# Two operand sums at the gate entry, made by GpSimd around its first weight split in place of VectorE

## The diff under test

GpSimd makes t3 for the row pairs 2 and 3, with the same three operations as VectorE did: one sum before its first weight split of the gates, one behind it. Before the first it waits for the fourth activation of branch D. VectorE no longer makes these two sums; ScalarE takes their high parts by GpSimd's counter. The order of the high parts on ScalarE is the same.

```diff
-MADE = [(5, 0), (6, 0), (5, 1), (6, 1), (5, 2), (6, 2), (5, 3), (6, 3), (7, 0), (7, 1), (7, 2), (7, 3), (4, 0), (4, 3)]
-MADE_POOL = [(4, 1), (4, 2)]
-HI_OF = MADE[:8] + MADE_POOL + MADE[8:]
+MADE = [(5, 0), (6, 0), (5, 1), (6, 1), (5, 2), (6, 2), (5, 3), (6, 3), (7, 0), (7, 1), (4, 0), (4, 3)]
+MADE_POOL = [(4, 1), (4, 2), (7, 2), (7, 3)]
+HI_OF = MADE[:8] + MADE_POOL[:2] + MADE[8:10] + MADE_POOL[2:] + MADE[10:]
...
-        for p in ORDER_IN:
+
+        def gate_t3(j):
+
+            x = h_quarters(j)
+            t3, part = g_opnd_f[7][:, j, 1, :], g_opnd_f[7][:, j, 0, :]
+            add(t3, x["hi", 0, 1], x["hi", 1, 1], ALU.subtract)
+            chain.link(add(part, x["lo", 0, 1], x["lo", 1, 1], ALU.subtract))
+            add(t3, t3, part, ALU.add).then_inc(g_t_pool, 1)
+
+        pool.wait_ge(dn_out, CT)
+        gate_t3(2)
+        gate_lo(0, 1)
+        gate_t3(3)
+        for p in ORDER_IN[1:]:
             gate_lo(0, p)
...
         gate_sum(0, 5)
-        gate_t3(2)
-        gate_t3(3)
         gate_p6(0)
```

## The computation

```python
h = rmsnorm(x, P['norm_mix_g'][l])
z = h @ w_in
a_u, b_h, b_b, b_c, c_uv, d_in, g_in = jnp.split(z, SPLIT_POINTS, axis=-1)
...
gates = jax.nn.sigmoid(g_in.reshape(Bn, L, N_BRANCH, D_MODEL) + b_gate)
merged = jnp.sum(gates * proj, axis=2)
```

## The kernel as it stood

| what | before |
|---|---|
| time, median of 3 runs | 2120.98 us (2120.12 to 2121.36) |
| span of the profiled execution | 2118.0 us |
| TensorE busy, share of the span | 2085.7 us, 98% |
| VectorE busy | 1402.8 us, 66% |
| GpSimd busy | 863.9 us, 41% |
| ScalarE busy | 641.5 us, 30% |
| gate products on summed operands: idle time of TensorE before them | 3.7 us |
| gate products on h itself: idle time of TensorE before them | 0.5 us |

### Profiler output for the unedited kernel

How to read it: one execution, slowest core, us unless ns; L and a number is a source line. 1 busy time by engine, 2 the same in 40 slices (tenths; PEclk the granted TensorE clock), 3 DMA queues, 4 the chain that set the end, 5 groups by cost and what they waited for, 6 DMA issues and landing times.

```text
span 2118.0 us, 35834 instructions
## 1 busy us (share of the span) xinstructions
PE 2085.7 (98%) x14741; PEld 2046.3 (97%) x14741; DVE 1402.8 (66%) x1662; ACT 641.5 (30%) x1048; POOL 863.9 (41%) x612
## 2 busy tenths in 40 slices
PE   8999999999999999999999999999999999999997
PEld 8999999999999999999999988999999999999997
DVE  5569899789343343366666264688889777755674
ACT  5332223134333334001111053142222223333335
POOL 4014100012444444445454453636666544544551
PEclk9999999999999999999999999999999999999999
DMA  8522432112424234555511146313565548554242
GB/s 245 164 75 90 146 112 92 55 52 94 123 86 121 89 118 170 173 177 174 190 40 40 30 159 230 112 63 127 179 216 179 168 145 275 185 177 154 89 155 85
DMA packets 232690, 283.55 MB, mean 134 GB/s; under 512 B 9945, under 2 KB 183001, under 8 KB 230472
## 3 DMA queue, kind: packets, MB, share of 16 engines
q1 hardware_dynamic: 212022, 247.74, 36.1%
q10 hardware_dynamic: 20257, 33.62, 4.4%
q0 software_dynamic: 256, 0.01, 0.0%
HBM read 200.86 MB, written 80.95 MB: 133 GB/s over the span
## 4 chain that ended last, share of the span: by engine, by line
PE 87%; DVE 8%; ACT 2%; issue 1%; DMA 1%; POOL 0%; ACTq 0%; DVEq 0%; SPq 0%
PE PS L1355 33%; PE PS L1862 16%; PE PS L1919 15%; PE PS L1638 15%; PE PS L1420 2%; PE PS L1384 1%; PE PS L1712 1%; DVE opnd L3313 1%; PE PS L1696 1%; PE PS L1733 1%; DVE w_lo L2744 1%; DVE x_res L3348 0%; DVE x_res L3334 0%; DMA xring<-in_x_prompt 0%; DVE tmp L3340 0%
## 5 line engine op out<-in xcount | busy, mean ns | idle before, releaser
L1862 PE MATMUL PS<-opnd,slot 128*128 128x272 f32 x2688 | 339.2, 288 | 3.3 <-DVE opnd L3313 2.8
L1862 PEld LDWEIGHTS PS<-opnd,slot 128*128 128x128 f32 x2688 | 337.9, 188 | 4.3 <-DVE opnd L3313 3.2
L1919 PE MATMUL PS<-opnd,slot 128*128 128x272 f32 x2640 | 332.9, 288 | 0.0
L1919 PEld LDWEIGHTS PS<-opnd,slot 128*128 128x128 f32 x2640 | 331.8, 188 | 0.0
L1188 POOL TENSOR_TENSOR slot<-raw_A,slot 128x512 fp32r<-128x512 f32 x160 | 250.8, 1569 | 198.5 <-ACT slot L1949 196.5
L1153 POOL TENSOR_TENSOR w_hi<-w_raw,ones 128x512 fp32r<-128x512 f32 x86 | 112.4, 1306 | 264.8 <-PE PS L1355 170.0
L1638 PE MATMUL PS<-g_opnd,g_slot 128*128 128x272 f32 x1536 | 196.3, 288 | 3.7 <-issue 3.2
L1638 PEld LDWEIGHTS PS<-g_opnd,g_slot 128*128 128x128 f32 x1536 | 194.1, 188 | 4.3 <-issue 3.5
L1949 ACT ACTIVATE slot<-raw_A 128x512 fp32r<-128x512 f32 x160 | 100.8, 631 | 236.7 <-PE PS L1919 190.1
L1355 PE MATMUL PS<-h_hi,w_hi 128*128 128x364 f32 x744 | 166.8, 332 | 0.9 <-DVE w_lo L2744 0.9
L1355 PE MATMUL PS<-h_lo,w_hi 128*128 128x364 f32 x744 | 164.0, 329 | 0.0
(11 more groups left out here) (395 smaller groups left out, 3933.7 us busy)
## 6 DMA issues: line engine op xcount, KB each, us to landing
hid_scratch<-stage SPq DMA_DIRECT2D x16, 1904.0 KB, 6.6
opnd<-hid_scratch SPq DMA_DIRECT2D x56, 544.0 KB, 6.0
tmp<-hid_scratch SPq DMA_DIRECT2D x32, 544.0 KB, 3.8
w_raw<-in_w_in SPq DMA_DIRECT2D x32, 512.0 KB, 4.1
g_raw_A<-in_w_in SPq DMA_DIRECT2D x64, 256.0 KB, 4.7
raw_A<-in_w_ff SPq DMA_DIRECT2D x32, 512.0 KB, 4.6
raw_A<-in_w_ff SPq DMA_DIRECT2D x60, 256.0 KB, 4.5
branch_scratch<-oring ACTq DMA_DIRECT2D x16, 544.0 KB, 2.7
```

The lines of the kernel that those rows point to most:

```text
L1862: mm = mmul(product_of(u, p)[:, c, :], w, x[:, HC * c:HC * c + HC], start=(j == 0 and e == 0), stop=(j == PAIRS - 1 and e == 2))
L1919: mm = mmul(product2_of(t)[:, c, :], w, x[:, part, HC * c:HC * c + HC], start=(j == 0 and e == 0), stop=(j == 2 * PAIRS - 1 and e == 2))
```

## On the chip

The edit hardly moved the run time (+0.21%).

The changed kernel takes 2124.07 us (median of 16 runs, 2122.86 to 2127.44), the kernel before 2120.12 us (16 runs beside it, 2119.04 to 2121.36). The ratio is 1.0021, with a 95% interval of 1.0015 to 1.0028 (the medians alone give 1.0019): about 4 us slower. The profiled execution took 2124.09 us, its span is 2121.9 us. In the median, a run's time is 1.7 us above its span in the kernel before and 2.15 us in the changed one, so 0.4 us of the loss lies outside the span, where the trace shows nothing.

A forecast was written before the change was run, and what follows sets the result against it. TensorE was taken to bound the kernel. About 6.5 us of turns added to VectorE against 5.3 us removed leaves it about 1 us late, growing TensorE's gaps by about 1 us: 2121.9 us, range 2117.7 to 2124.8.

The forecast's parts named there:

- The gain: TensorE at the gate entry: two sums off VectorE (5.3 us) alone close most gaps, about 3.5 us, at most 4.2.
- The turns: Gate entry: VectorE's and GpSimd's additions run one by one, making VectorE about 6.5 us later ahead of its weight sums.
- 8.2 us of turns less 1.5 us: GpSimd's six additions of about 1.36 us each, less some 1.5 us falling beside VectorE's reads from PSUM: about 6.5 us.
- what the second product waits for: Second gate product: its low weights, behind GpSimd's second sum, come some 2 us after TensorE wants them at 503.83 us.
- the later gaps: TensorE's idle times before later gate products: they move, and their sum grows by about 1 us.
- its later drains: VectorE at the later drains of the gate entry: about 1 us late, against the 5.3 us removed.
- The balance: Whole kernel: TensorE's gaps grow by about 1 us in sum, giving 2121.9 us, range 2117.7 to 2124.8.
- within 0.2%: Whole kernel: time the same within 0.2%, chance 0.84; faster had 0.06, slower 0.10.
- The forecast of a clear loss: Gate entry: turns cost VectorE the full 8.2 us, second product waits 4 us, later drains stay late; near 2125.5 us.

The follow-up runs named there:

- the first reordered kernel: Kernel before, with ScalarE copying the first product out ahead of product 7's last high part and VectorE draining products two and three before product 4's sums: 2121.12 us.
- reordered twice: The first reordered kernel, with ScalarE's branch B tail rows and second unit's first high weights ahead of product 4's last two high parts: 2119.07 us.

## Review

### Why the change is slower, and where the prediction fell short

The kernel became 4 us slower (2120.12 to 2124.07 us) because the six additions that GpSimd took over held VectorE up by 6.5 us, just ahead of a drain that frees the PSUM banks of the second gate product. TensorE stood still for 6.03 us there, and its clock fell to 0.50, the lower of its two levels, before it went on.

**The gain was sized about right.** The prediction put the gain alone at 3.5 us and capped it at the 4.2 us that TensorE stood idle at the gate entry. With the two sums left out on every engine the kernel took 2115.86 us, 4.3 us less, and one wait of 0.42 us was left there.

**The turns were right, their sum in part by luck.** The prediction held that VectorE and GpSimd do such additions one by one, and that VectorE would reach its weight sums about 6.5 us late. It reached the first at 502.02 us, not 495.46: 6.6 us late. VectorE's additions took 1.77 to 1.89 us beside GpSimd's, 0.72 us alone. With memsets, which only write, in place of the additions on GpSimd the kernel took 2120.21 us, no more than before: the additions cost, not any work on GpSimd. With one of the two sums on GpSimd the kernel took 2122.10 us, about half of the loss. But the prediction had 8.2 us of turns less 1.5 us beside VectorE's reads from PSUM. In the trace GpSimd's additions take 9.7 us, and none of them runs beside those reads, as GpSimd waits then for its first weights. VectorE loses 3.4 us on its own sum, 2.2 us on two tap multiplications and 1.0 us on a small copy beside GpSimd's first weight split.

**The step that failed: what the second product waits for.** The prediction said that it waits for its low weights, some 2 us. The weights did come 2.2 us late (at 506.06 us; the product before ended near 503.8). But the product also needs a pair of banks that VectorE's last drain of branch B frees, and that drain slipped with VectorE, to 508.26 us. In the kernel before it had ended at 503.1 us, with 0.7 us to spare, and the prediction did not look at that margin. When the drain was moved ahead of one of VectorE's sums, the second product did wait 2.00 us, for the weights; the kernel still took 2124.06 us, because VectorE was as late as before and that sum was now missing behind the drain. The wait in the changed kernel was three times the one in the forecast.

**The term that was missing: the clock.** The prediction had nothing for it. Behind the wait the next 24 matmuls took 4.99 us in place of 3.20. With TensorE kept busy through the wait by useless matmuls, they took 3.26 us and the kernel 2122.86 us, 1.2 us less than the change (a gap of 0.53 us that the change had closed opened again).

**What came back.** The prediction let the later gaps stay and grow by about 1 us in sum. Instead TensorE became so late that VectorE was never again the last: the waits of 1.84 and 1.32 us and the smaller ones closed. VectorE was 2.5 us late at its later drains, not 1 us, because it stood idle for 4.4 us until the second product was done. From start to start, the second product's wait cost TensorE 6.2 us and the clock 1.8 us, and the stretch from the third product to the second unit's second product became 4.9 us shorter. With TensorE 0.2 us earlier at the entry, that leaves it 2.9 us late there (532.80 for 529.91 us).

The last 1.0 us between the two traces came at the entry to the feed-forward part, where the clock dipped to 0.66 in the changed kernel and not in the kernel before. The traces give no sign that this dip belongs to the change: seven of the thirteen kernels show it, among them the one without the two sums (2115.86 us) and the fastest reordered one (2117.94 us), and not the one with one sum on GpSimd or the one with the drain ahead. Another 0.4 us lies outside the span. It is there in every kernel in which GpSimd works at the entry both ahead of its first weight split and right behind it, with memsets too; with one sum on GpSimd it is 0.2 us, and with both sums behind the third weight split under 0.1 us. Its cause stays open.

The balance was forecast as +1 us with "within 0.2%" likeliest; the measured +4 us (0.19% by the medians, 0.21% by the ratio) lies in the range, at the edge of what was called the same. That is partly luck: 4 us more wait and 1.8 us of clock that the forecast did not have were set off by some 4 us of gaps that closed. The forecast of a clear loss, near 2125.5 us through a 4 us wait of the second product, was nearer to what happened.

**Most of the gaps close by order alone.** With all sums on VectorE, bank-freeing drains first and three operations of ScalarE moved, the kernel took 2117.94 us, 2.3 us less than the kernel before; its interval of 0.9982 to 1.0000 just touches no gain. An order that differs from it in the place of one high part on ScalarE took 2119.07 us, and 2123.13 us in the changed kernel (with one more sum put behind the drain).

### What to carry to other kernels

Before work goes from VectorE to GpSimd, price what it costs VectorE too, for as long as GpSimd's operation reads SBUF beside VectorE's: here 9.7 us of additions delayed VectorE by 6.5 us to save it 5.3. Then list everything the first consumer behind that stretch waits for, drains of PSUM banks included, and the margin of each; the one with 0.7 us to spare, not the obvious operand, set the wait. A wait of TensorE can cost its clock too: 1.8 us behind the 6.03 us here. Three shorter waits were no remedy: with 2.00, 0.92 and 2.07 us the clock fell as well, and the kernel took 2124.06 us.

### What the runs showed of the hardware

- The granted clock did not fall by the length of TensorE's wait alone. At the gate entry it fell behind waits of 2.07 us (drain ahead of one sum), 2.15 us (the first reordered kernel), 2.46 us (reordered twice) and 2.71 us (one sum on GpSimd), but not behind 2.31 us (both sums late on GpSimd) or 2.88 us (the change in the reordered kernel). At the entry to the feed-forward part it fell behind 2.17 us in three kernels and stayed at 1.00 behind 2.17 us in three others.
- A VectorE operation on tiles in SBUF with one tensor input, the tap multiplication, also waits for GpSimd's additions: two took 3.12 us, 0.91 without. One with an input in PSUM does not: 1.35 us beside GpSimd, 1.34 alone.
- VectorE's copy of 16 columns took 0.90 us beside a GpSimd memset and 0.17 us without one. The Trainium skill ("SBUF — State Buffer", section "Who interferes with whom") says that copies can enter a mode that takes the ports shared with GpSimd; this copy agrees.
